# Sigmoid times its argument as one Silu on ScalarE, for q and for the output gate of the mixer

**Profiler page.** How to read it: one execution, slowest core, us unless ns; L and a number is a source line. 1 busy time by engine, 2 the same in 40 slices (tenths; PEclk the granted TensorE clock), 3 DMA queues, 4 the chain that set the end, 5 groups by cost and what they waited for, 6 DMA issues and landing times. The chain is left out here.

```text
span 1387.3 us, 18887 instructions
## 1 busy us (share of the span) xinstructions
PE 1198.5 (86%) x6574; PEld 762.7 (55%) x6574; DVE 796.2 (57%) x1290; ACT 435.2 (31%) x695; POOL 223.7 (16%) x117
## 2 busy tenths in 40 slices
PE   1779798988979897997959999999999999999991
PEld 1669686877878686646424444444444444444440
DVE  7867767768686777543154444444444444444447
ACT  3445554645455455302002222222222222222220
POOL 2423233324232323100010000000000000000000
PEclk9889999999999998996979999999999999999996
DMA  5021212021130303067007999999999999999932
GB/s 228 8 119 35 91 34 91 34 91 66 59 118 7 125 0 121 0 256 304 0 29 296 396 391 389 389 383 403 394 387 399 389 390 400 393 397 381 386 137 106
DMA packets 49155, 299.12 MB, mean 216 GB/s; under 512 B 7776, under 2 KB 9184, under 8 KB 16624
## 3 DMA queue, kind: packets, MB, share of 16 engines
q1 hardware_dynamic: 43664, 278.95, 49.5%
q0 software_dynamic: 5472, 19.93, 4.9%
HBM read 294.65 MB, written 4.19 MB: 215 GB/s over the span
## 5 line engine op out<-in xcount | busy, mean ns | idle before, releaser
L417 PE MATMUL pair<-hT,w_parts 128*128 128x264 f32 (+1 forms) x2112 | 388.3, 344 | 16.1 <-PEq L403 16.1
L417 PEld LDWEIGHTS pair<-hT,w_parts 128*128 128x128 f32 x2112 | 328.9, 194 | 62.9 <-issue 19.6
L1105 PE MATMUL pair<-raw,xgT 128*64 128x512 f32 x1152 | 254.5, 594 | 0.0
L211 POOL TENSOR_TENSOR w_parts<-w_raw,w_parts 128x1024 fp32r<-128x1024 f32 x68 | 175.8, 2587 | 383.9 <-ACT w_parts L206 383.9
L1218 DVE TENSOR_TENSOR acc<-acc,pair 128x512 f32<-128x512 f32 x296 | 180.3, 682 | 18.0 <-PE pair L1124 18.0
L1105 PEld LDWEIGHTS pair<-raw,xgT 128*64 128x64 f32 x1152 | 83.2, 138 | 164.9 <-issue 164.9
L1140 PE MATMUL pair<-raw,aT 128*64 128x512 f32 x576 | 131.5, 598 | 17.1 <-ACT aT L1188 17.1
L1123 PE MATMUL pair<-y_hi,ST 128*128 128x512 f32 x296 | 123.0, 415 | 22.5 <-ACT xgT L1175 20.9
L1231 DVE TENSOR_TENSOR act_a<-act_s,pair 128x256 f32<-128x256 f32 x36 | 15.2, 421 | 218.2 <-ACT act_s L1183 218.2
L1253 POOL DMA_INDIRECT xg<-h_rows,idx x38 | 35.8, 941 | 597.1 <-DVE idx L1212 596.0
L1124 PE MATMUL pair<-y_lo,ST 128*128 128x512 f32 x296 | 116.1, 392 | 0.0
(11 more groups left out here) (263 smaller groups left out, 1328.0 us busy)
## 6 DMA issues: line engine op xcount, KB each, us to landing
raw<-in_w_gate_up SPq DMA_DIRECT2D x144, 1024.0 KB, 10.1
raw<-in_w_down SPq DMA_DIRECT2D x72, 1024.0 KB, 7.6
w_raw<-in_w_in SPq DMA_DIRECT2D x36, 1024.0 KB, 6.6
xin<-in_x SPq DMA_DIRECT2D x4, 512.0 KB, 5.3
ws_gu<-in_ws_gate_up SPq DMA_DIRECT2D x1, 2048.0 KB, 8.4
h_rows<-acc SPq DMA_DIRECT2D x4, 512.0 KB, 16.5
out<-acc SPq DMA_DIRECT2D x4, 512.0 KB, 2.6
lw<-in_lru_w SPq DMA_DIRECT2D x8, 128.0 KB, 4.1
```

The lines of the kernel that those rows point to most:

```text
L211: pool.tensor_tensor(w[:, n % PARTS, 1], w_raw[:, n // 2, n % 2], w[:, n % PARTS, 0].bitcast(F32), ALU.subtract).then_inc(sem("w_lo_ready" ...
L417: last = pe.matmul(o, w[:, n % PARTS, pw, k * P:(k + 1) * P], hT[ph][:, k, of], start=(k == 0 and m == 0), stop=(k == KB - 1 and m == 2))
L1105: last = pe.matmul(GU[half[s], :], xgT[h][:, (KB // 2) * c + k, half[s]], raw[:, ring_slot(PAIR * h + s, c), k * 2 * F:(k + 1) * 2 * F], s ...
```

**Old kernel.**

| what | value |
|---|---|
| time, median of 3 runs | 1387.31 us (1386.85 to 1388.29) |
| the profiled execution, its own time | 1389.1 us |
| its span | 1387.3 us |
| TensorE matmul busy | 1198.5 us (86%) |
| VectorE busy | 796.2 us (57%) |
| ScalarE busy | 435.2 us (31%) |
| GpSimd busy | 223.7 us (16%) |
| granted TensorE clock, mean | 0.944 |

**Reference program.**

```python
q, f_pre, v, g_out, lru_x, lru_g, gate_hg, gate_lru = split(h @ w_in + b_in)
qf = silu(q)                                   # x * sigmoid(x)
# chunkwise over 64 frames: b = cumsum(log f), scores and state from
#   qf * exp(b - b_mid), k * exp(b_mid - b), qf * exp(b), k * exp(b_last - b)
o = o * rsqrt(mean(o^2) + eps) * norm_g
y_hg = o * silu(g_out)
merged = sigmoid(gate_hg) * y_hg + sigmoid(gate_lru) * y_lru
```

**Change tried.** For q and for the output gate, ScalarE's Sigmoid into a scratch tile and VectorE's product of (bank + bias) with it become one Silu of ScalarE, which writes q or sg[0]. The semaphores that say that the bank is free, q_taken and o_taken, are raised by ScalarE. VectorE's wait for q moves behind its wait for the exponentials.

```diff
                     act.wait_ge(pe_sem["q_done"], j + 1)
-                    act.activation(eq[:], BQ_[:, 0:T], ACT.Sigmoid, bias=c(C_BQ)).then_inc(sem("sigq_ready"), 1)
+                    act.activation(q[:], BQ_[:, 0:T], ACT.Silu, bias=c(C_BQ)).then_inc(sem("q_taken"), 1)
                     split_hi(act, j, 6)
...
                     act.wait_ge(pe_sem["o_done"], j + 1)
-                    act.activation(sg[0][:], BV_[:, 0:T], ACT.Sigmoid, bias=c(C_BG)).then_inc(sem("sigo_ready"), 1)
+                    act.activation(sg[0][:], BV_[:, 0:T], ACT.Silu, bias=c(C_BG)).then_inc(sem("o_taken"), 1)
                     split_hi(act, j + 1, 0)
...
-                    v.wait_ge(sem("sigq_ready"), j + 1)
-                    v.scalar_tensor_tensor(q[:], BQ_[:, 0:T], c(C_BQ), eq[:], ALU.add, ALU.mult).then_inc(sem("q_taken"), 1)
-                    v.wait_ge(sem("q_taken"), j + 1)
                     st.add(v.tensor_tensor(eq[:].rearrange("p (c i s) -> p (c i) s", c=NCH, i=NSUB),
...
                     v.wait_ge(sem("exps_ready"), j + 1)
+                    v.wait_ge(sem("q_taken"), j + 1)
                     st.add(v.tensor_tensor(q_in[:], q[:], eq[:], ALU.mult))
...
-                    v.wait_ge(sem("sigo_ready"), j + 1)
-                    v.scalar_tensor_tensor(sg[0][:], BV_[:, 0:T], c(C_BG), sg[0][:], ALU.add, ALU.mult).then_inc(sem("o_taken"), 1)
                     v.wait_ge(sem("l_taken"), j + 2)
```

**Estimate beforehand.** It took TensorE as busy but for its wait for k_st, 56.0 us in eight heads, ended by a VectorE and ScalarE chain. Sum: 1387.3 - 5.9 + 2.4 = 1383.8 us; predicted 1383.7 us, range 1381 to 1386.8.

**Effect.** About level: a run takes 0.31% less time than it did.

Over 20 runs each, the changed kernel took 1383.84 us in the median (1377.51 to 1385.18), the kernel before 1387.95 us (1385.58 to 1389.58). The ratio is 0.9969, with a 95% interval of 0.9961 to 0.9976: 4.1 us less. The profiled execution of after took 1384.87 us, with a span of 1383.0 us (1387.3 us before), and a mean granted clock of 0.947 (0.944).

A forecast was written before the change was run, and what follows sets the result against it.

The forecast's parts named there:

- VectorE's product for q: In VectorE's chain to k_st in each head: removing it brings the transposes 0.74 us earlier, 8 x 0.74 = 5.9 us.
- The gate's product: Output gate's product on VectorE (0.75 us), off the path since VectorE then waits 4.81 us for gx: its loss gives nothing.
- One more table load per head: On ScalarE, after the gate's Silu: the recurrence's four sigmoids need a load of 1.28 us that they did not need.
- The load costs TensorE: At TensorE's block waiting for ii: it comes 0.25 to 0.45 us later per head, 2 to 3.6 us over eight.
- the wait's own latency: At TensorE's wait for ii: could raise the delay per head from 0.25 us to up to 0.45 us.
- The sum: Whole kernel: 5.9 us saved and 2.4 us taken back by the table load, 1387.3 to 1383.8 us.

**Why the prediction was right in its total and not in all its steps.**

The main cause of the measured 4.1 us: TensorE waits less for k_st, since VectorE's product for q is gone from the chain to it. The stretch of each head that ends in the transposes of k_st is 6.24 us shorter in sum (260.19 to 253.95), and 0.56 us more comes in the first head. Of this 1.92 us go to a table load and 2.25 us to a slower clock of TensorE; the mixer ends 2.5 us earlier. The profiled spans differ by 4.3 us: the other 1.8 us come behind the mixer, where nothing was changed.

- VectorE's product for q stands in the chain to k_st and is worth 8 x 0.74 = 5.9 us: right, a little small. With the first head the transposes come 6.8 us earlier in sum. With Silu for q alone it was 5.49 us in the seven later heads, 0.78 us each.
- The gate's product gives nothing: nearly right. Given up alone, with its table load, it made the kernel 3.9 us slower. But the stretch to the transposes was 0.79 us shorter in sum then (259.40 against 260.19), 0.34 us in the second head and 0.12 to 0.15 us in the fourth, sixth and eighth; VectorE's sum that writes merged, at the end of the head before, starts 0.35 us sooner ahead of the second head and 0.12 to 0.13 us sooner ahead of the others. Why it does was not followed.
- One more table load per head: right. It stands ahead of the sigmoids of the recurrence, 1283 ns each, eight times.
- The load costs TensorE 0.25 to 0.45 us per head, 2 to 3.6 us in all: right at its lower end, and the 0.2 us that were allowed for the wait's own latency did not show. The stretch up to the block behind ii grew from 4.55 to 4.79 us, 1.92 us in sum. With the gap overfilled by 44 small matmuls and the clock at 2.4 GHz, whole heads grew by 0.25 us (66.31 to 66.56).
- The sum, which took the rest of the head as unchanged: this step failed. The prediction priced no clock. The transposes and the projection of l, the same 29 matmuls, took 2.25 us more in sum, since they began earlier and ran longer at 1.2 GHz. In the fifth head they took 8.13 us at a mean granted clock of 0.74 in place of 7.57 us at 0.80: the clock rose 4.2 us behind their start and not 3.1. From the fourth head to the seventh this and the load ate all but 0.14 us of a saving of 3.4 us. In the last head it went the other way (8.01 us in place of 8.95), because there the slow clock had lasted longer before.

The predicted 1383.7 us (its own sum gives 1383.8) against 1383.84 therefore holds a cancellation, and that it came so close is luck: the mixer gave 2.5 us and not the 3.5 us of the sum, and the stages behind it gave 1.8 us that the sum did not have. That these 1.8 us belong to the change is not shown. The shared expert's matmuls, 29.82 us before, took 29.14 us after, since they ran 2.9 us at 1.2 GHz in place of 4.3, and 29.3 to 29.4 us with q's part or the gate's part alone; the whole part behind the mixer varied from 815.3 to 817.5 us over kernels that are the same there.

That it is the clock, and not VectorE or ScalarE, was shown by filling most of the gap with 24 small matmuls that nobody reads. In both kernels the stretches of VectorE's chain and of the load then differed as before (-6.19 and +1.93 us). But the kernel with the change now had, from the second head on, a gap of 0.6 to 0.8 us, over which the clock stayed at 2.4 GHz. Without the change it was 1.4 to 1.9 us, and the clock was lower behind it in six heads of seven. The same 29 matmuls took 6.17 us against about 7.7 us, and the kernel 1372.4 us against 1386.77 us. So the same edit is worth 4 us where the slow clock stays, and 14 us where it lets the clock stay up (12.3 of them in the mixer). No pair of runs had a gap left and the clock at 2.4 GHz behind it on both sides, so what the change is worth there is not shown. On this the Trainium skill, page "TensorE: Matmul & The Clock Gate", section "What's actually happening", states that "the default state is throttled, and activity releases the throttle"; the rows agree: the transposes and the projection took 6.17 us where the small matmuls ended 0.6 to 0.8 us before them, and 7.5 to 8.95 us behind the gaps of 6.7 to 7.7 us of the kernel before.

**What to carry to other kernels.**

When a change shortens a wait of TensorE in which its clock falls, price the matmuls behind the wait too: read the granted clock of that stretch before and after, since an earlier start at 1.2 GHz can give the saving back, as it did in the middle heads here. A function that saves VectorE a product may need a table of its own; look for the next function behind it, and for who waits for that one. If a wait can't be removed, measure what filling it is worth, in number of matmuls too: 44 ran over the gap and lost 7.4 us, while 24 alone gained nothing clear of noise, and 24 together with the change gained 15.2 us over the kernel before.

**What the runs showed of the hardware that was not expected.**

- Behind 24 small matmuls, an idle rest of 1.4 to 1.9 us was followed by a stretch at a mean granted clock of 0.78 to 0.81 in seven heads of eight; one of 0.6 to 0.8 us by a stretch at 1.00 in eight of eight.
- The end of the slow clock did not move with the matmuls: in the fifth head they began 1.6 us earlier after the change, and the clock rose about 0.5 us earlier.
- The clock also fell without such a gap: with the gate's Silu alone, in two of eight heads, behind a block of small matmuls and a wait of 0.17 us, where it cost 1.55 us in one (8.84 against 7.29 us) and 1.52 us in the other. In the kernel before with 44 small matmuls in the gap it fell once in the same stretch with no wait at all (8.84 against 7.26 us).
- 44 matmuls of 128x64 in float32, one after another, took 0.225 us each at 2.4 GHz (9.93 us in all); the trace shows each as two instructions.
